# Output projection ordered by halves of columns in a streaming-encoder block

## The diff under test

`WO` computed its eight products by token tile, with the two column halves inside, after waiting for all four weight pieces; the slots of all four were given back after the last product. Now the column half is the outer loop on all three engines; each half waits for its own two pieces, and gives their slots back after its own last product. VectorE waits before a temporary is used again for the addition four products earlier, which is now that of the same token tile in the first half. The number and size of the loads, matmuls and vector operations are the same.

```diff
--- before.py
+++ after.py
@@ -362,7 +362,7 @@
             VIEW["wmo", i] = kview(wmo_s, 0, 8, 256 * i, 256 * i + 256)
             FREE_AT["wmo", i] = ("yb", 2 * i + 1)
             VIEW["wout", i] = kview(wout_s, 4 * (i % 2), 4 * (i % 2) + 4, 512 * (i // 2), 512 * (i // 2) + 512)
-            FREE_AT["wout", i] = ("wo", NTT - 1, 1)
+            FREE_AT["wout", i] = ("wo", NTT - 1, i // 2)
         VIEW["wukv", 0] = wukv_s.rearrange("p (o two) h d -> p o (two h d)", o=1)
         FREE_AT["wukv", 0] = ("vv", NTT - 1, 1)
         for i in range(16):
@@ -832,10 +832,10 @@
                     yield
 
             def WO(n):
-                for k in range(4):
-                    pe.wait_ge(*arrived(n, "wout", k))
-                for tt in range(NTT):
-                    for hf in range(2):
+                for hf in range(2):
+                    for k in range(2):
+                        pe.wait_ge(*arrived(n, "wout", 2 * hf + k))
+                    for tt in range(NTT):
                         i = take(("wo", n, tt, hf), "all")
                         for kc in range(8):
                             pe.wait_ge(*at("m_p", (n, kc)))
@@ -1477,10 +1477,10 @@
                 if j == 0:
                     dve.wait_ge(*at("gate_in0", b))
                 for k in range(8):
-                    tt, hf = divmod(k, 2)
+                    hf, tt = divmod(k, 4)
                     dve.wait_ge(*full(("wo", n, tt, hf)))
                     if k >= 4:
-                        dve.wait_ge(*at("o_p", (n,) + divmod(k - 4, 2)))
+                        dve.wait_ge(*at("o_p", (n, tt, 0)))
                     elif n > 0:
                         dve.wait_ge(*at("f2_p", (n - 1, 1, 3)))
                     DVE.tensor_tensor(out=tmp[:, 4 + k % 4, :], in0=PB[where(("wo", n, tt, hf))][:, :], in1=gate_bc[:, 0, 512 * hf:512 * hf + 512], op=ALU.mult).then_inc(*free(("wo", n, tt, hf)))
```

## The program it belongs to

```python
gates = jax.nn.sigmoid(merge_logits + b_merge[l])
gate_a, gate_b = gates[..., :D_MODEL], gates[..., D_MODEL:]
mixed = (gate_a * y_a + gate_b * y_b) @ w_out[l]          # the output projection
x = x + gate1[:, None, :] * mixed

h2 = modulate(rms_norm(x, norm2_g[l]), shift2, scale2)    # needs whole rows of x
ff = jnp.square(jax.nn.relu(h2 @ mlp_w1[l])) @ mlp_w2[l]
x = x + gate2[:, None, :] * ff
```

## Where the time went without the edit

| | |
|---|---|
| time, three runs | 3815.32, 3461.59, 3736.54 us (median 3736.54) |
| profiled execution, its own time | 3457.27 us |
| its span, slowest core | 3456.2 us (cores 3429.2 to 3456.2) |
| TensorE busy | 2850.3 us, 82% |
| ScalarE busy | 1628.6 us, 47% |
| VectorE busy | 1385.6 us, 40% |
| GpSimd busy | 793.4 us, 23% |
| mean DMA rate | 142 GB/s |
| chain that ended last | PE 61%, DMA 9%, DVE 8%, POOL 5%, issue 5%, ACT 4% |

### Its profile

The page is one execution under the profiler, slowest core; times in us unless marked ns, Lnnn a source line. Parts: engine busy times, 40 slices in busy tenths (PEclk is TensorE's granted clock), DMA queues, the critical chain, the costliest instruction groups (busy, mean ns, idle before and its releaser), DMA issues.

```text
span 3456.2 us, 48678 instructions; the slowest of 8 cores (3429.2 to 3456.2 us)
## 1 busy us (share of the span) xinstructions
PE 2850.3 (82%) x13952; PEld 1294.2 (37%) x13952; DVE 1385.6 (40%) x2006; ACT 1628.6 (47%) x3437; POOL 793.4 (23%) x956
## 2 busy tenths in 40 slices
PE   3475559758887989979899889987998989899988
PEld 0131124323443434434344434443444434444443
DVE  1133313335534553354434532457435552444410
ACT  0123433345434764458734652465345762579630
POOL 1002102141123312141121513151215113140142
PEclk8696669889999999999999999999999999999999
DMA  8968984694545436364363635454545445454543
GB/s 150 174 177 140 156 137 142 139 154 139 152 120 138 139 117 182 111 152 133 107 183 117 169 113 170 140 149 122 158 121 151 132 121 158 130 139 123 174 134 128
DMA packets 615621, 491.75 MB, mean 142 GB/s; under 512 B 131316, under 2 KB 564836, under 8 KB 614632
## 3 DMA queue, kind: packets, MB, share of 16 engines
q1 hardware_dynamic: 485008, 399.61, 41.6%
q0 software_dynamic: 21536, 67.25, 10.9%
q10 hardware_dynamic: 108824, 21.78, 3.2%
HBM read 485.77 MB, written 74.32 MB: 162 GB/s over the span
## 4 chain that ended last, share of the span: by engine, by line
PE 61%; DMA 9%; DVE 8%; POOL 5%; issue 5%; ACTq 4%; ACT 4%; SPq 1%; another core or an unknown queue 1%; DVEq 0%; POOLq 0%
PE ps_b L639 21%; PE ps_b L864 11%; PE ps_b L800 6%; PE ps_b L633 6%; PE ps_b L815 6%; PE ps_b L842 3%; DVE sb_lat_tm L1442 3%; DMA sb_slot<-win_s 2%; DMA sb_actT<-w_ada 2%; ACTq L1024 2%; PE ps_b L599 2%; ACTq L1022 2%; DMA sb_slot<-w_s 1%; DMA sb_slot<-wout_s 1%
## 5 line engine op out<-in xcount | busy, mean ns | idle before, releaser
L639 PE MATMUL ps_b<-sb_hT,sb_slot 128*128 128x512 bf16 x3328 | 791.8, 389 | 136.5 <-ACT sb_tmp L1148 85.3
L1120 ACT ACTIVATE sb_tmp<-ps_b,sb_rsk 128x512 bf16<-128x512 f32 (+3 forms) x1280 | 712.6, 622 | 196.9 <-PE ps_b L800 170.5
L800 PE MATMUL ps_b<-sb_qT,sb_big 100*128 100x512 bf16 (+3 forms) x1280 | 454.4, 361 | 113.3 <-ACT sb_tmp L1120 106.6
L864 PE MATMUL ps_b<-sb_slot,sb_actT 128*128 128x512 bf16 x2048 | 528.1, 386 | 20.0 <-DVE sb_tmp L1503 13.2
L639 PEld LDWEIGHTS ps_b<-sb_hT,sb_slot 128*128 128x128 bf16 x3328 | 318.8, 99 | 528.2 <-issue 195.0
L815 PE MATMUL ps_b<-sb_tmp,sb_big 128*128 128x512 bf16 (+3 forms) x1280 | 453.9, 361 | 41.9 <-DMA sb_big<-val_s 27.3
L1657 POOL TENSOR_TENSOR sb_actT<-sb_tmp 128x512 bf16<-128x512 f32 x256 | 265.1, 1039 | 650.8 <-ACT sb_tmp L1148 487.9
L633 PE MATMUL ps_b<-sb_slot,sb_hT 128*128 128x512 bf16 (+1 forms) x1536 | 351.0, 389 | 58.3 <-DMA sb_slot<-win_s 58.3
L1442 DVE RECIPROCAL sb_lat_tm<-sb_tmp 64x512 f32<-64x512 f32 x96 | 321.4, 3348 | 16.8 <-DVE sb_tmp L1434 16.2
L864 PEld LDWEIGHTS ps_b<-sb_slot,sb_actT 128*128 128x128 bf16 x2048 | 197.5, 99 | 243.2 <-issue 41.1
L1671 POOL TENSOR_TENSOR sb_x<-sb_x,sb_tmp 128x512 f32<-128x512 f32 x64 | 80.4, 1269 | 785.5 <-DVE sb_tmp L1503 785.0
(11 more groups left out here) (157 smaller groups left out, 2966.9 us busy)
## 6 DMA issues: line engine op xcount, KB each, us to landing
sb_slot<-w_s SPq DMA_DIRECT2D x256, 512.0 KB, 4.9
sb_slot<-win_s SPq DMA_DIRECT2D x160, 512.0 KB, 5.1
sb_big<-val_s SPq DMA_DIRECT2D x56, 512.0 KB, 4.3
sb_actT<-w_ada SPq DMA_DIRECT2D x12, 2048.0 KB, 19.0
sb_R<-x SPq DMA_DIRECT2D x32, 512.0 KB, 5.3
w_s<-mlp_w POOLq DMA_DIRECT2D x16, 1024.0 KB, 18.5
sb_slot<-wgo_s SPq DMA_DIRECT2D x32, 512.0 KB, 5.4
sb_slot<-wmo_s SPq DMA_DIRECT2D x32, 512.0 KB, 5.5
```

Source lines behind the costliest of these rows:

```text
L639: ins = PE.matmul(PB[i][:, :], lhsT=wv[:, kc, c0:c0 + 128], rhs=src[:, kc, :], start=(kc == 0), stop=(kc == 7))
L800: ins = PE.matmul(PB[p][:, 0:w], lhsT=kbuf[g % 3][:, (k0 + kt) * 128:(k0 + kt + 1) * 128], rhs=qT[:, h, c0:TB], start=True, stop=True)
L864: ins = PE.matmul(PB[acc[tt]][:, :], lhsT=actT[:, f, tt * 128:(tt + 1) * 128], rhs=wv[:, i, :], start=(f == 0), stop=(f == 31))
L1120: ACT.activation(out=pts[s % 4][:, 0:w], in_=PB[where(("s", n, h, kt))][:, 0:w], func=AF.Exp, scale=rsk[:, kt, h:h + 1]).then_inc(*free((" ...
```

## A guess before measuring

TensorE was taken to set the pace, interrupted by two DMA waits. Terms 19 + 27 + 9 - 2 gave 53 us at most; 46 taken from the undisturbed 3457 us gave 3411 us, range 3392 to 3440.

## Timing with the edit

New time over old: 0.9846, so faster.

| | kernel before | changed kernel |
|---|---|---|
| median | 3600.51 us (4 runs; 3736.54 in the three known at the forecast) | 3407.11 us (4 runs) |
| fastest | 3461.59 us | 3406.99 us |
| ratio | | 0.9846, 95% interval 0.983 to 0.9861 |
| span of the profiled execution | 3456.2 us | 3405.9 us |
| mean span of its 8 cores | 3440.2 us | 3389.8 us |

The medians of before can only be understood with one fact: in part of its runs the cores of one die had a lower granted clock, and the ratio leaves such runs out on both sides. By the ratio the change takes 1.54%, about 53 us. It is within 2% and clear of the measurement's uncertainty.

The account below looks back on a forecast made before the run.

Parts of the forecast that it names:

- the first wait: Before the output projection, waiting for its fourth weight piece: 19.1 us over eight blocks, nearly all expected to go.
- the second: After the projection, waiting for the next block's first input weights: 3.97 us in the block shown, 27 us over seven boundaries.
- The clock: TensorE runs slowly after a wait: about 5 us expected from output matmuls and 4 us from first latent tiles.
- Nothing from the other latent tiles: Latent tiles behind the first bring no gain, because the next transposes already wait 1.39 us for the normalization.
- the first tile's 4 us: First latent tile after each of seven boundaries: 0.6 us faster each, 4 us in all.
- The feared side: Normalization pushed behind latent work on ScalarE and VectorE; TensorE waits 5 to 8 us per boundary, time near 3470 us.
- the discount: Some of the gain of 53 us at most comes back as later waits, so 46 us is taken.
- slow matmuls of the projection: Output matmuls average 395 ns against 379 median, some 8 us in 512; about 5 us expected to be gained.
- later normalization of the last block: Residual rows complete only in the second half; the last block, without a latent stage between, loses perhaps 2 us.
- sum of 53 us at most: Whole kernel: 19 + 27 + 9 - 2 = 53 us, the most the change could gain.
- the base: The undisturbed 3457 us from which the forecast subtracted its 46 us.

## Looking back

### Why the prediction was right in its mechanism and wrong in its base and in the size of its terms

The main cause: the change removed two waits of TensorE for weights, which sat at every block boundary and were nothing but the rule for when a weight slot is waited for and given back. Over seven boundaries, by the mean of the cores, the wait for the output weights fell from 17.1 to 0.0 us and that for the next block's latent weights from 29.0 to 0.1 us; with the higher clock behind both, the boundaries take 57.0 us less (337.2 to 280.2). The kernel's time fell by 1.54% (0.983 to 0.9861), about 53 us.

**The two waits: right.** The forecast said that waiting for two weight pieces at a time would remove the first wait, and giving their slots back at half of the stage the second. With the slots given back late again only the second came back (30.0 us) and the kernel took 0.9939 of the time before; with all four pieces waited for again only the first came back (16.5 us) and it took 0.993. Neither needs the other: the two kernels save 19.6 and 33.3 us at the boundaries, 52.9 together, and the whole change 57.0.

**The clock: right in cause.** The forecast had matmuls run slowly after a wait, both those of the projection and the first tile of 128 tokens of the latent product. With the waits kept and TensorE merely kept busy in them, the granted clock behind the second wait was 1.00 instead of 0.60, and the boundaries took 11.1 us less; the kernel took 0.9963 (0.994 to 0.9985). The page "TensorE: Matmul & The Clock Gate" of the Trainium skill, section "HAM oscillation — how this bites in real kernels", describes this pattern: groups of matmuls with a DMA wait between them, where each group starts at the lower clock again. Here the trace agrees for the wait of about 4 us, with the first latent tile at 2.5 us on average behind it and 1.62 without it: it was slow at 48 of 56 boundaries (seven on each of eight cores). Behind the shorter wait for the output weights the 64 projection matmuls ran slowly at 24 of 56.

**Nothing from the other latent tiles: right, and the first tile's 4 us by luck.** The forecast gave 0.6 us per boundary to the first latent tile and nothing to those behind it, because TensorE waits for the normalization afterwards. The time from the first latent matmul to the last of the normalized rows fell by 6.3 us in seven boundaries, just what the first tile gained (6.2); the other tiles gave nothing. The gain was 0.9 us each (2.5 to 1.62) and not 0.6, since the forecast took one boundary's 2.37 us for the slow tile and the mean of the tiles behind it, 1.74 us, for the fast one. But 2.3 us were lost again: in the changed kernel TensorE waits longer for the normalized rows (16.0 us instead of 10.6), and the 29 transposes behind that wait ran slower than 1.78 us at 29 of 56 boundaries (up to 3.25 us), before at 8. What was left is 3.9 us. With TensorE kept busy ahead of these transposes none of them ran slowly, and the stretch took 167.4 us instead of 171.0.

**The feared side did not come.** The forecast's strongest way to a loss was that rows of the residual which are complete later would push the normalization back at every boundary. With only the order changed, both DMA waits kept, the part of the kernel from first to last projection took 2760.7 us on four cores against 2760.4 on all eight (2757.9 on the same four) of the kernel before, and the wait for the normalized rows was 9.2 us against 10.6. The margin was thinner than the forecast had it: it let the first square of the normalization begin 22.5 us after the projection's first matmul, a delay that still held the 4 us wait which the change removes. In the changed kernel it begins after 17.6 us (core 7), and the last row of the residual is complete after 16.3. Only the last block, where no latent stage stands between, pays: the part from its last projection matmul to the end grew by 1.9 us, the 2 us forecast, but only 0.9 of it is the later normalization; the rest went with a lower granted clock behind it.

**The step that failed: the size of the waits, and the discount.** In the forecast's terms, by the mean of the cores (us):

| term | forecast | measured |
|---|---|---|
| wait for the output weights, 8 blocks | 19 | 20.9 |
| wait for the latent weights, 7 boundaries | 27 | 28.9 |
| slow matmuls of the projection | 5 | 5.5 |
| slow first latent tile, less what the transposes lose | 4 | 3.9 |
| hand-over from product to product, which no idle row counts | - | 2.1 |
| later normalization of the last block | -2 | -1.9 |
| sum | 53 | 59.4 |
| given back as later waits | -7 | -3.6 |
| start of the kernel, ahead of the changed code | - | -5.3 |
| in all, profiled executions | 46 | 50.5 |

The 5.3 us at the start are TensorE's wait for other weights (79.8 us before, 85.9 after); it was 83.3 to 86.4 us in five other kernels, one of which had both old waits.

The two waits were put at 46 us and measured 49.8. The forecast took the wait of one boundary, 3.97 us, for all seven; the seven of that core sum to 30.1 us, two of them with 5.58 and 4.82. Its other wait was the row of one core, 19.1 us, where the eight cores have 20.9. Then it took 7 us off for later waits, on no row, and half of that came back. So the sum of 53 us at most was exceeded, and the 46 us, 1.33%, lie outside the interval of 48 to 59 us (0.983 to 0.9861 of 3461.59). That about 53 us came out by the ratio is no proof of the sum of 53: its terms were 6 us too small, and what came back elsewhere made up for that. Why 3.6 us came back between the boundaries is open; the largest part of it is 2.3 us more of idle time that ScalarE ended (86.4 to 88.7 us, ahead of 512-column products of the gates, the merge and the feed-forward part).

**And the base.** The forecast named a time, 3411 us, counted from the profiled execution's 3457 us. The time measured, 3407.11 us, lies in its range of 3392 to 3440. But the table's median of before was 3736.54 us, 8% above that execution, and counted from there 3411 us would be a fall of 8.7%, which nothing in the change could bring; applied to that median, the ratio gives 0.9846 * 3736.54 = 3679 us, far outside the range. The forecast did say what it counted from, but passed over that the two bases disagree. The ratio it meant was 3411 / 3457 = 0.9867, and 0.9846 was measured.

### What to carry to other kernels

When weights stream through a ring of slots, look at what each slot's return hangs on: a piece whose last use is in the middle of a stage, but which is returned at its end, moves the wait to the start of the next stage. Order the products so that pieces are used up one after the other, wait for each only when it is wanted, and check that what is left of the stage (here 7 us) exceeds one load (4.9 us). Price such a wait with the low clock behind it, 11 us of 57 here, and expect some of the gain to turn up as a later wait with a low clock of its own, as at the transposes. Add up a wait over all its occurrences and cores instead of multiplying one of them, and take something off the sum only where a row speaks for it.

### What the runs showed of the hardware

A wait of 2.33 us ahead of the transposes of the normalized rows was enough for a lower clock behind it on some cores and not on others: at the same boundary the 29 transposes took 3.24 us on core 7 and 1.78 us on core 0, each behind 2.33 us of wait. Cores 7 and 0 (start, us, instructions, idle before):

```profile
1801.89 3.24 PE L626 MATMUL ps_b<-sb_identb,sb_KQ 128*128 128x128 bf16 x29 [2.33 <-DVE sb_KQ L1236]
1801.63 1.78 PE L626 MATMUL ps_b<-sb_identb,sb_KQ 128*128 128x128 bf16 x29 [2.33 <-DVE sb_KQ L1236]
```

Over all boundaries and cores of the changed kernel, nearly all with 2.3 us of wait, 29 of 56 of these groups ran slower. The longer wait for the latent weights, 3.6 to 5.7 us in the kernel before, was no certain case either: at 8 of 56 boundaries the first latent tile behind it ran at full speed. Whether the clock falls isn't settled by the length of the wait alone; what decides it stays open. And matmuls whose products are thrown away keep the clock up: with 3.4 us of them in a wait of 3.9 us, the granted clock behind it was 1.00 instead of 0.60.
